# Rope scores of a hybrid encoder block as two 64-row tiles, with the query's rotation summed by a matmul

**Profile.** The page is one execution under the profiler, slowest core; times in us unless marked ns, Lnnn a source line. Parts: engine busy times, 40 slices in busy tenths (PEclk is TensorE's granted clock), DMA queues, the critical chain, the costliest instruction groups (busy, mean ns, idle before and its releaser), DMA issues.

```text
span 3692.3 us, 64289 instructions; the slowest of 8 cores (3684.4 to 3692.3 us)
## 1 busy us (share of the span) xinstructions
PE 3590.4 (97%) x25406; PEld 2208.3 (60%) x25406; DVE 1261.8 (34%) x1610; ACT 1384.4 (37%) x2144; POOL 310.1 (8%) x248
## 2 busy tenths in 40 slices
PE   5899999999999999999999999999999999999998
PEld 2445555677777777744466666654446666665444
DVE  4663434323222222156533333320004433332003
ACT  4652000466666666722244444420114444442001
POOL 0000000000000000000012222210002222121000
PEclk9999999999999999999999999999999999999999
DMA  8423322100000000746634644357655754334644
GB/s 206 160 90 63 57 47 46 30 2 2 2 2 2 2 2 2 132 123 164 177 69 81 103 78 78 71 115 158 133 128 147 179 101 81 75 75 81 143 79 123
DMA packets 89826, 314.42 MB, mean 85 GB/s; under 512 B 39864, under 2 KB 40248, under 8 KB 62392
## 3 DMA queue, kind: packets, MB, share of 16 engines
q0 software_dynamic: 22464, 168.31, 25.9%
q1 hardware_dynamic: 67072, 142.00, 12.7%
HBM read 428.24 MB, written 50.34 MB: 130 GB/s over the span
## 4 chain that ended last, share of the span: by engine, by line
PE 93%; DMA 3%; DVE 2%; ACT 1%; issue 1%; DVEq 0%; SPq 0%; ACTq 0%; POOLq 0%
PE psall L745 33%; PE psall L773 16%; PE psall L603 9%; PE psall L683 7%; PE psall L660 6%; PE psall L662 6%; PE psall L719 3%; PE psall L724 3%; DMA xt<-xall 2%; PE psall L570 2%; PE psall L585 2%; PE psall L633 1%; PE psall L625 1%; PE psall L619 1%; ACT hsk L795 1%
## 5 line engine op out<-in xcount | busy, mean ns | idle before, releaser
L745 PE MATMUL psall<-h2T,wu 128*128 128x342 bf16 x8448 | 1232.5, 308 | 5.3 <-DVE h2T L1226 4.4
L745 PEld LDWEIGHTS psall<-h2T,wu 128*128 128x128 bf16 x8448 | 818.3, 97 | 419.6 <-issue 6.0
L896 ACT ACTIVATE PT<-psall 128x768 bf16<-128x768 f32 (+1 forms) x768 | 568.4, 741 | 311.2 <-PE psall L662 303.1
L773 PE MATMUL psall<-wdn,actT 128*128 128x512 bf16 x2816 | 608.1, 379 | 0.0
L773 PEld LDWEIGHTS psall<-wdn,actT 128*128 128x128 bf16 x2816 | 275.5, 98 | 332.0
L660 PE MATMUL psall<-QhN,KhT 128*128 128x384 bf16 (+1 forms) x1536 | 460.9, 309 | 1.6 <-ACT PT L896 1.4
L662 PE MATMUL psall<-QhR,kropeT 128*128 128x384 bf16 (+1 forms) x1536 | 461.2, 309 | 0.0
L1235 DVE SCALAR_TENSOR_TENSOR tg<-ug,ctab,tg 128x1024 f32<-128x1024 f32 x88 | 113.0, 1284 | 766.5 <-ACT tg L964 766.5
L683 PE MATMUL psall<-Vh,PT 128*128 128x129 bf16 x4352 | 374.0, 220 | 0.1
L683 PEld LDWEIGHTS psall<-Vh,PT 128*128 128x128 bf16 x4352 | 306.5, 98 | 83.4 <-issue 0.9
L603 PE MATMUL psall<-hT,win 128*128 128x410 bf16 (+1 forms) x1920 | 334.1, 336 | 0.0
(11 more groups left out here) (144 smaller groups left out, 2574.6 us busy)
## 6 DMA issues: line engine op xcount, KB each, us to landing
wu<-w_up POOLq DMA_DIRECT2D x88, 1024.0 KB, 8.9
wdn<-w_dn POOLq DMA_DIRECT2D x32, 1408.0 KB, 13.4
xt<-xall SPq DMA_DIRECT2D x32, 1024.0 KB, 6.2
xo<-xall SPq DMA_DIRECT2D x16, 1024.0 KB, 10.7
x_kept<-xo SPq DMA_DIRECT2D x16, 1024.0 KB, 11.3
win<-w_chb POOLq DMA_DIRECT2D x24, 512.0 KB, 5.5
wo<-w_o POOLq DMA_DIRECT2D x4, 2048.0 KB, 39.9
xb<-x_kept SPq DMA_DIRECT2D x32, 256.0 KB, 6.9
```

Of the source, the lines that this page charges most:

```text
L745: mm = pe.matmul(ps[fl.bank][:, 0:n], wu[wi][:, half, k, :], h2T[:, k, c0:c0 + n], start=k == 0, stop=k == KC - 1)
L773: mm = pe.matmul(ps[fl.bank][:, :], actT[:, c, t * 128:(t + 1) * 128], wdn_at(p, fb * NQ + q)[:, i, :], start=c == 0, stop=c == NUP - 1)
L896: act.activation(PT[slot][:, :, 0:n], psall[:, a:a + 2, 0:n], AF.Exp, scale=SCALE).then_inc(exp_done.up(m), 1)
```

**Timings so far.**

- time, median of 3: 3693.42 us (3693.26 to 3697.13)
- profiled execution, its own time: 3693.86 us
- its span on the slowest core: 3692.3 us (cores 3684.4 to 3692.3)
- granted TensorE clock, mean of a core: 0.992 to 0.994 of full speed
- PE busy: 3590.4 us, 97% of the span
- ACT busy: 1384.4 us, 37%
- DVE busy: 1261.8 us, 34%
- L660, the 128-channel part of the scores: 1536 matmuls, 460.9 us busy
- L662, the rope part of the scores: 1536 matmuls, 461.2 us busy
- L896, the exp: 768, 568.4 us busy
- attention, 700 to 1500 us of the span: PE busy 795.42 us, ACT 507.00 us, granted clock 1.00

**Task.**

```python
h = rmsnorm(x, attn_norm_g)
z = h @ w_in                       # c_q | c_kv | k_rope | gate_b | gate_c | sc_h
q = (rmsnorm(c_q) @ w_q_b).reshape(b, s, 8, 192)
q = concat([q[..., :128], apply_rope(q[..., 128:], cos, sin)])
kv = (rmsnorm(c_kv) @ w_kv_b).reshape(b, s, 8, 256)
k_nope, v = kv[..., :128], kv[..., 128:]
k = concat([k_nope, broadcast(apply_rope(k_rope, cos, sin), 8 heads)])   # 128 + 64
scores = einsum('bqhd,bkhd->bhqk', q, k) / sqrt(192)
attn = einsum('bhqk,bkhd->bqhd', softmax(scores), v)                     # no mask
y_conv = gate_b * conv3(gate_c * sc_h)
x = x + concat(rmsnorm(attn), rmsnorm(y_conv)) @ w_o
u = conv3(rmsnorm(x) @ w_ffn_up) + b
x = x + (silu(u[..., :5632]) * u[..., 5632:]) @ w_ffn_down
return rmsnorm(x, final_norm_g)
```

**Modification.** The rope key still holds its 64 rows twice, in rows 0 to 63 and 64 to 127. The two halves of the query's rotation now go to a float32 buffer, a new unit Qd sums them with one float32 matmul against `twin` (ones where row and column agree modulo 64), which leaves the sum twice in the 128 rows of QhR. In a step, both 128-row matmuls come first, then the two rope matmuls of 64 rows each, one chunk on rows 0 to 63, the other on rows 64 to 127, into different banks.

```diff
         for g in range(NG):
-            us += [("Qn", h, g), ("Qr", h, g)]
-        return us
+            us += [("Qn", h, g)] + ([("Qd", h, g - 1)] if g else []) + [("Qr", h, g)]
+        return us + [("Qd", h, NG - 1)]
...
+    place[0] = aC3
+    qrot = [sb("qrot%d" % i, [128, 384], F32) for i in range(2)]
...
+                elif kind == "Qd":
+                    n = AGROUPS[i][1]
+                    qr = unit_fill["Qr", h, i]
+                    pe.wait_ge(emptied[qr.bank], qr.turn)
+                    mm = pe.matmul(ps[f.bank][:, 0:n], twin[:, :], qrot[i % 2][:, 0:n], start=True, stop=True)
...
                 if j == 0:
-                    for kind in ("Qn", "Qr"):
+                    for kind in ("Qn", "Qd"):
...
                     pe.matmul(ps[a + u][:, 0:n], KhT[hb][:, kc * 128:(kc + 1) * 128], QhN[hb][:, c0:c0 + n],
                               start=True, stop=False)
-                    mm = pe.matmul(ps[a + u][:, 0:n], kropeT[:, kc * 128:(kc + 1) * 128],
-                                   QhR[hb][:, c0:c0 + n], start=False, stop=True)
+
+                for u in range(2):
+                    kc, r = 2 * j + u, slice(64 * u, 64 * u + 64)
+                    mm = pe.matmul(ps[a + u][:, 0:n], kropeT[r, kc * 128:(kc + 1) * 128], QhR[hb][r, c0:c0 + n],
+                                   start=False, stop=True)
...
+                elif kind == "Qd":
+                    c0, n = AGROUPS[i]
+                    dve.tensor_copy(QhR[hb][:, c0:c0 + n], ps[f.bank][:, 0:n]).then_inc(emptied[f.bank], 1)
                 else:
                     c0, n = AGROUPS[i]
-                    dve.tensor_tensor(QhR[hb][:, c0:c0 + n], ps[f.bank][:, 0:n], qT[:, c0:c0 + n],
+                    if i >= 2:
+                        qd = unit_fill["Qd", h, i - 2]
+                        dve.wait_ge(filled[qd.bank], qd.turn)
+                    dve.tensor_tensor(qrot[i % 2][:, 0:n], ps[f.bank][:, 0:n], qT[:, c0:c0 + n],
                                       ALU.mult).then_inc(emptied[f.bank], 1)
```

More of the change, by code:

```diff
@@ L133, in units @@
         for g in range(NG):
-            us += [("Qn", h, g), ("Qr", h, g)]
-        return us
+            us += [("Qn", h, g)] + ([("Qd", h, g - 1)] if g else []) + [("Qr", h, g)]
+        return us + [("Qd", h, NG - 1)]
     first = units(0)
-    steps = [("unit", u, turns.take(MISC)) for u in first]
+    steps = [("unit", u, turns.take(MISC)) for u in first[:16]]
     steps.append(("rootB", None, turns.take(MISC)))
+    steps += [("unit", u, turns.take(MISC)) for u in first[16:]]
     order = [(h, g, j) for h in range(NH) for g in range(NG) for j in range(16)]
@@ L523, in x_rows @@
         return slice(NOWN + c0, NOWN + c0 + rows)
-    last_unit = {kind: unit_fill[kind, NH - 1, 7 if kind in "KV" else NG - 1] for kind in ("K", "V", "Qn", "Qr")}
+    last_unit = {kind: unit_fill[kind, NH - 1, 7 if kind in ("K", "V") else NG - 1] for kind in ("K", "V", "Qn", "Qr", "Qd")}
     LAST = (NH - 1, NG - 1, 15)
@@ L1436, in sp_out @@
         sp.dma_start(out=gbo[:, :], in_=gbc3[1]).then_inc(gbc_in.up(1), 16)
-        sp.wait_ge(filled[rootB_fill.bank], rootB_fill.turn)
+        f = last_unit["Qd"]
+        sp.wait_ge(filled[f.bank], f.turn)
         for oi in range(2):
```

**Outcome.** Run time went up by 1.9%.

| | before | after |
|---|---|---|
| time, median | 3695.28 us | 3764.3 us (3759.53 to 3765.88) |
| ratio to before, 95% interval | | 1.0187 [1.0171, 1.0203] |
| span of the profiled execution | 3692.3 us | 3758.0 us |
| PE busy | 3590.4 us | 3662.5 us |
| scores, the 128-channel part, busy | 460.9 us | 347.9 us |

The kernel is 1.87% slower, 69 us, where 147 us were forecast. A full step has 384 queries and a short one 132; a step's length is the distance from its first score matmul to that of the next step, read off the timeline of the whole attention stage. The last two rows of the table hold the whole difference: 62.0 and 5.9 us of the 67.8 us by which the mean span grew.

What follows compares the result with a forecast made beforehand. The prediction took TensorE to bound attention. To 3693 us it added 90 us for full steps, 32 us for short ones and 28 us for Qd units, giving 3843 us; it predicted 3840 us, range 3670 to 3925 us.

Steps and rivals of the forecast that it cites:

- TensorE binds attention: Attention: TensorE busy 795 of 800 us, so its gains or losses move the end, gains only to about 0.85 us a step.
- Two rope matmuls side by side: Attention steps: the pair saves 0.13 us in each of 640 full steps, about 0.02 us in each of 128 short ones.
- A change costs: Attention steps: switching between 128 and 64 rows costs about 0.15 us on entry, 0.12 us back, 0.27 us a step.
- A full step grows: Attention, 640 full steps: each grows by a net 0.14 us, 90 us in all.
- A short step grows: Attention, 128 short steps: each grows by a net 0.25 us, 32 us in all.
- 48 float32 units: Qd units on TensorE: 0.65 us for 384 columns, 0.25 us for 132, 28 us in all, hardly hidden.
- The other side: Attention steps: 64-row work slips in without gap, saving some 90 us less 28 us, about 3630 us; chance of faster 0.22.

**Why the prediction had the direction right and the size wrong.**

The main cause of the loss is the change between 128-row work and 64-row tiles, twice in each of 768 attention steps. Each change left TensorE without a matmul for 0.10 to 0.11 us, 0.21 us a step, while the pair of rope matmuls saved 0.16 us in a full step (384 queries) and 0.06 us in a short one (132). With the 64-row tiles alone, without the extra units that sum the two halves of the query's rotation (one half is left out of each chunk's scores), the cores' spans were 38 and 41 us longer than before on two chips; with the extra units alone they were 28 us longer. With four changes in a step in place of two, and no pair, the full step grew from 1.04 to 1.41 us and the kernel took 4032.55 us. In the whole change, 69 us were lost, where 147 us were forecast.

The Trainium skill, TensorEngine Tiling (Array Packing), Key Properties, says that changing the tiling mode drains TensorE. The traces agree in that TensorE starts nothing for 0.10 to 0.11 us at each change; what it does in that time they don't show.

Point by point:

- *TensorE binds attention, so what it gains or loses moves the end.* Right. The exp waited 0.23 us for the scores in a full step of the changed kernel, 0.18 us before, and the stretch from the first score matmul to the output projection grew by 62 us.
- *Two rope matmuls side by side save 0.13 us in a full step, after 0.03 us of stagger.* Right in kind, too small; the 0.03 us stood on no row. With both on the same rows, so that they run one after the other, a full step took 1.20 us against 1.04 us: the pair saves all of the 0.16 us. A pair is recorded with 0.34 us, one matmul with 0.333 us, which leaves under 0.01 us of stagger. The Trainium skill, TensorE: Matmul & The Clock Gate, Part 3, Measured speedup vs the span model, adds about 4 ns for each further tile that runs beside the first; the rows agree within their rounding.
- *A change costs 0.15 us on the way in and 0.12 us on the way out, 0.27 us a step.* This is the step that failed, in size and not in kind. In the steps themselves it is 0.10 and 0.11 us. It was worked out from a 4-row float32 transpose between 128-row work, with full transposes taken to stand 0.085 us apart, which their weight loads give (three in 0.31 us, one recorded with 0.14 us). The full transposes themselves stand 0.11 us apart in the kernel before (914.29 to 914.40):

```profile
815.88 0.22 PE L695 MATMUL psall<-ident,attn 4*128 4x4 f32 x1
...
914.29 0.50 PE L695 MATMUL psall<-ident,attn 128*128 128x128 f32 x3
...
914.40 0.38 PE L695 MATMUL psall<-ident,attn 128*128 128x128 f32 x2
```

The full transpose ahead of the 4-row one starts at 815.66, so 0.21 to 0.22 us before it, and 0.10 to 0.11 us of that is gap: the same as in the steps. The next matmul starts at 816.03, 0.15 us behind the 4-row transpose; with a gap of 0.10 to 0.11 us, some 0.05 us of that would be the transpose itself (an estimate), which the forecast mostly counted as gap.

- *A full step grows by 0.14 us, 90 us in all.* It grew by 0.05 us, 640 x 0.05 = 32 us; with the tiles alone all full steps together grew by 26 us, as some of before were longer than 0.99 us. Errors of 0.06 and 0.03 us, small beside a step of 0.99 us, were large beside a difference of two terms that nearly cancel. Most of the surplus came from here, some 60 us.
- *A short step grows by 0.25 us, 32 us in all.* It grew by 0.11 us in the mean, from 0.52 to 0.63 us, 128 x 0.11 = 14 us; with the tiles alone all short steps together grew by 12 us. The gap is 0.21 us there too and the pair saves 0.06 us, which makes 0.15 us on a step that took 0.46 us; but many took 0.56 us already and grew by 0.06 us only. The forecast took every short step as bound by matmuls alone; the steps of 0.56 us end 0.14 us behind the end of an exp, as if they waited for it, which no run put to the test.
- *48 float32 units cost 28 us, hardly hidden.* Right in size: with these units alone the spans were 28 us longer. One of 384 columns takes 0.70 us and not 0.65 us, but waits of the query units for VectorE, 5.4 us before, are 1.6 us in the changed kernel. With these units alone the stretch of the steps took 20 us more; the first head's units, ahead of the steps, took 5.9 us longer in the changed kernel (35.5 against 29.6 us from the first K unit to the first score matmul).
- *The other side: no gap, about 3630 us.* Did not come; a gap stands at every change that was looked at.

The terms as measured, 38 us for the tiles (26 in the full steps, 12 in the short ones), 20 and 6 us for the extra units, make 64 us of the 68 us by which the mean span grew; 4 us are not assigned. The steps' own growth, 32 + 14 = 46 us, is more than the 38 us; less waiting of the query units for VectorE with the tiles alone (1.9 against 5.4 us) is part of that.

What the array does in the gap is not shown. That the next load and matmul start together, and only well after the columns of the last matmul have gone in, fits an array that first runs empty. It fits as well that a weight load can't be worked off behind matmuls of another tiling: a load is recorded with 0.09 to 0.10 us, about the length of the gap. No run told these two apart.

**What to carry to other kernels.**

Matmuls of 64 rows that run in pairs gain one matmul's columns for each pair, and each block of them inside 128-row work costs two gaps, here 0.21 us together. One pair of matmuls with 384 columns saves 0.16 us and doesn't pay for that. Two pairs in one block would save 0.32 us for the same 0.21 us, an estimate from these numbers that was not tried (it would want four score banks at once). Where a forecast is the difference of two nearly equal terms, read each start to start from the same kind of instruction as in the change, or widen the range by what their errors do to the difference.

**What the runs showed of the hardware that was not expected.**

The gap is the same on the way into 64-row tiles and on the way out (0.10 to 0.11 us), and it doesn't depend on the columns: with 132 columns a rope pair starts 0.21 us after the first of two 128-row matmuls that stand 0.055 us apart (816.09 to 816.30), 0.10 us late. The 4-row transpose of the kernel before has it too, 0.10 to 0.11 us on the way in. A matmul of 96 rows between matmuls of 128 rows has no such gap (0.16 to 0.17 us from start to start, a full step of 1.00 us against 0.99 us).

The 34 one-column matmuls of the convolution's row sums (rootB) are followed by a stretch at half clock in the kernel before. Windows of its slowest core: the end of rootB, the first steps behind it, and later ones (behind the busy times of the five engines stand the granted clock, the DMA share and GB/s):

```profile
690.00:693.50 3.50, 3.50 (x27) 3.50 (x26) 0.00 (x0) 0.00 (x0) 0.00 (x0) 0.79 0.01 2
693.60:697.00 3.40, 2.80 (x11) 1.06 (x10) 0.26 (x2) 2.01 (x4) 0.00 (x0) 0.50 0.00 0
...
702.00:706.00 4.00, 4.00 (x36) 2.65 (x35) 0.69 (x1) 2.04 (x3) 0.00 (x0) 0.97 0.00 0
```

The granted clock falls to 0.50 (1.2 GHz) behind them and is back at 0.97 to 1.00 (2.4 GHz) some 9 us later; each of the eight cores has one such stretch there. The change moved rootB ahead of the first head's query units, and the stretch at half clock moved only in part. On core 7 the granted clock was 0.74 in the 8.6 us behind rootB, over those units, and 1.00 in the first steps. On core 0 it fell twice, behind rootB (0.84 in 670 to 692 us) and again in the first steps (0.72 in 699 to 705 us). On core 5 it was 1.00 in 670 to 692 us and fell only in the first steps (0.66 in 692 to 697 us). So rootB doesn't bring the fall by itself, and what else decides it is not shown. It is a few microseconds either way.
